# Retention and gated-MLP decoder step on 8 cores: ScalarE's keys placed ahead of the sample state's copy, and a reordered set of first loads

## The edit

On ScalarE the copy and the store of sample state g move from the end of step g to step g + 1, behind its keys and ahead of its normal. The first half of x gets a semaphore of its own, and the first projection waits for the second half only before its fifth matmul. The SP queue issues cos and sin once slab 0's last tile has landed (before: its first tile), and mask and kdec once slab 1 has (before: x of block 0 and slab 0). Slabs 3, 4 and 5 are issued at steps 5, 8 and 10 (before: 6, 7 and 8). In the stage of layer 0's output projection, the sample's own output and residual go two tiles earlier and VectorE's spatial set-up one tile later.

```diff
@@ tensor_program
                 if h == 0 and i == 0:
-                    pe.wait_ge(xT_ld[b], 32 if b == 0 else 16)
+                    pe.wait_ge(xh_ld if b == 0 else xT_ld[b], 16)
...
                 for k in range(8):
+                    if n == 0 and i == 0 and k == 4:
+                        pe.wait_ge(xT_ld[0], 16)
...
-                if tc == 10:
+                if tc == 8:
                     pe.wait_ge(strn_dve, strn_no[('g', 3)] + 1)
                     sample_out(0, gTs, 12, SPOS)
@@ scalar_program
                         if g > 0:
+                            sample_state(g - 1)
                             normal(g - 1)
                         gate(g)
                         state(g)
...
                     if n < NU and ia >= 4:
                         values(n, ia)
-                    if g >= 0:
-                        sample_state(g)
...
+            sample_state(NG - 1)
             normal(NG - 1)
...
-                if tc == 10:
+                if tc == 8:
                     sample_out_half(0)
@@ vector_program
-                if tc == 11:
+                if tc == 9:
                     sample_residual(0)
...
-                if tc == 9:
+                if tc == 10:
                     dve.tensor_scalar(wb8[:], wb8[:], 0.5, None, ALU.mult).then_inc(wb_dve, 1)
@@ gpsimd_program
             for hf in range(2):
-                pool.dma_start(out=XT[:, 0, 4 * hf:4 * hf + 4, :], ...).then_inc(xT_ld[0], 16)
+                pool.dma_start(out=XT[:, 0, 4 * hf:4 * hf + 4, :], ...).then_inc(xT_ld[0] if hf else xh_ld, 16)
...
-                    if g in (6, 7, 8):
-                        load_slab(g - 3)
+                    if g in (5, 8, 10):
+                        load_slab({5: 3, 8: 4, 10: 5}[g])
...
-                if tc == 11:
+                if tc == 9:
                     pool.wait_ge(smv_dve, 5)
@@ sync_program
-            sp.wait_ge(q0_ld[0], 16)
+            sp.wait_ge(q0_ld[3], 16)
             load_cs(0)
...
-            sp.wait_ge(xT_ld[0], 32)
-            sp.wait_ge(q0_ld[3], 16)
+            sp.wait_ge(slab_ld[1], 16)
             sp.dma_start(out=mask[:], in_=v3(di['mask16'], 4)).then_inc(cst_ld, 16)
             sp.dma_start(out=kdec[:], in_=di['kdec16']).then_inc(cst_ld, 16)
...
-                if tc == 8:
+                if tc == 7:
                     sp.wait_ge(sgt_pool, 4)
                     sp.dma_start(out=Rs[:], in_=di['xs']).then_inc(xs_ld, 16)
```

More of the change, by code:

```diff
@@ L202, in build_program @@
         xT_ld = [sem(f"xT_ld{b}") for b in range(NB)]
+        xh_ld = sem("xh_ld")
         q0_ld = [sem(f"q0_ld{i}") for i in range(4)]
@@ L1297, in gpsimd_program @@
             for hf in range(2):
-                pool.dma_start(out=XT[:, 0, 4 * hf:4 * hf + 4, :], in_=di['xT'][0][:, 4 * hf:4 * hf + 4, :]).then_inc(xT_ld[0], 16)
+                pool.dma_start(out=XT[:, 0, 4 * hf:4 * hf + 4, :], in_=di['xT'][0][:, 4 * hf:4 * hf + 4, :]).then_inc(xT_ld[0] if hf else xh_ld, 16)
             for t in range(1, 4):
```

## What the kernel has to compute

```python
def _retention_block(q, k, v, s0, lg):
    ...
    scores = jnp.einsum('bihd,bjhd->bhij', q, k) * decay[None]
    o = jnp.einsum('bhij,bjhe->bihe', scores, v)
    cross = jnp.exp((idx[:, None] + 1.0) * lg[None, :])
    o = o + jnp.einsum('bihd,bhde->bihe', q, s0) * cross[None, :, :, None]
    k_dec = k * jnp.exp((L - 1.0 - idx)[:, None] * lg[None, :])[None, :, :, None]
    s1 = jnp.exp(L * lg)[None, :, None, None] * s0 + jnp.einsum('bjhd,bjhe->bhde', k_dec, v)
    return o, s1

def _retention_mixer(x, s0, pos, w_in, gn_gain, w_out):
    h = x @ w_in
    q, k, v, g = jnp.split(h, [RET_QKW, 2 * RET_QKW, 2 * RET_QKW + RET_VW], axis=-1)
    q = _rotary(q..., pos)                       # cos and sin tables
    k = _rotary(k..., pos) * (RET_DK ** -0.5)
    ... # scan of _retention_block over chunks, normalise o per head
    y = (jax.nn.silu(g) * o) @ w_out
# prompt: s0 = 0;  sample: one token per sequence, s0 = state_ret (512 KB per sequence and head here)
```

## Where the time went without the edit

| | value |
|---|---|
| time, median of 3 runs | 1158.81 us (1157.89 to 1160.15) |
| time of the profiled execution | 1155.67 us |
| span of the profiled execution, slowest core (core 6) | 1153.7 us |
| spans of all cores | 1142.0 to 1153.7 us |
| TensorE matmul busy | 1077.3 us (93%) |
| VectorE busy | 777.3 us (67%) |
| GpSimd busy | 523.1 us (45%) |
| ScalarE busy | 450.4 us (39%) |

### Profiler output for the unedited kernel

How to read it: one execution, slowest core, us unless ns; L and a number is a source line. 1 busy time by engine, 2 the same in 40 slices (tenths; PEclk the granted TensorE clock), 3 DMA queues, 4 the chain that set the end, 5 groups by cost and what they waited for, 6 DMA issues and landing times.

```text
span 1153.7 us, 20680 instructions; the slowest of 8 cores (1142.0 to 1153.7 us)
## 1 busy us (share of the span) xinstructions
PE 1077.3 (93%) x5753; PEld 492.4 (43%) x5866; DVE 777.3 (67%) x1191; ACT 450.4 (39%) x665; POOL 523.1 (45%) x708
## 2 busy tenths in 40 slices
PE   3997898999899999999999989999999999999996
PEld 1343343444344444444444434444444444444443
DVE  1474676677676767676877866755567759655687
ACT  0454555556555555554432243333310233333200
POOL 4265556666576656674521220533332107534322
PEclk9899999999999999999999999999999999999998
DMA  9989997658775687679897469533345634922232
GB/s 148 217 195 206 232 238 201 202 178 185 225 207 184 171 235 178 197 189 255 263 252 245 146 123 199 117 74 74 73 78 173 130 68 72 187 55 57 75 115 108
DMA packets 72285, 188.28 MB, mean 163 GB/s; under 512 B 7104, under 2 KB 15648, under 8 KB 65728
## 3 DMA queue, kind: packets, MB, share of 16 engines
q0 software_dynamic: 8496, 54.66, 29.0%
q1 hardware_dynamic: 46272, 98.73, 28.1%
q10 hardware_dynamic: 17408, 33.56, 7.9%
HBM read 180.57 MB, written 61.01 MB: 209 GB/s over the span
## 4 chain that ended last, share of the span: by engine, by line
PE 70%; DMA 10%; DVE 6%; issue 6%; POOL 3%; ACT 2%; DVEq 0%; ACTq 0%; POOLq 0%; SPq 0%
PE ps L666 18%; PE ps L543 11%; PE ps L637 8%; PE ps L424 8%; PE ps L436 6%; PE ps L426 6%; DMA sb_stu<-st 3%; DMA sb_slab<-w 2%; DMA sb_lnb<-ln_bias 2%; PE ps L473 2%; PE ps L507 1%; PE ps L460 1%; PE ps L648 1%; PE ps L407 1%; DMA sb_gTi<-gscr 1%
## 5 line engine op out<-in xcount | busy, mean ns | idle before, releaser
L666 PE MATMUL ps<-sb_XT,sb_slab 128*128 128x512 bf16 x999 | 228.0, 379 | 2.6 <-DVE sb_tanh L1195 1.3
L666 PEld LDWEIGHTS ps<-sb_XT,sb_slab 128*128 128x128 bf16 x1024 | 97.7, 98 | 108.9 <-issue 1.7
L1402 POOL TENSOR_TENSOR sb_YT<-sb_gelu,sb_mixt 128x512 bf16<-128x512 f32 x64 | 81.2, 1269 | 134.3 <-DVE sb_mixt L1184 134.3
L424 PE MATMUL ps<-sb_XT,sb_slab 128*128 128x512 bf16 x503 | 120.9, 383 | 17.4 <-DMA sb_XT<-xT 15.2
L426 PE MATMUL ps<-sb_slab,sb_XT 128*128 128x512 bf16 x500 | 122.1, 386 | 5.2 <-DMA sb_slab<-w 4.0
L436 PE MATMUL ps<-sb_slab,sb_XT 128*128 128x512 bf16 x493 | 118.7, 383 | 1.2 <-issue 0.7
L927 DVE SCALAR_TENSOR_TENSOR sb_stu<-sb_stu,ps 128x1024 f32<-128x1024 f32 x64 | 78.1, 1220 | 60.9 <-PE ps L508 50.2
L725 ACT ACTIVATE sb_s1b<-sb_stu 128x1024 bf16<-128x1024 f32 x64 | 67.6, 1056 | 125.9 <-DVE sb_stu L927 125.9
L543 PE MATMUL ps<-sb_slab,sb_gTi 128*128 128x512 bf16 x499 | 112.7, 379 | 2.6 <-DMA sb_gTi<-gscr 1.9
L1283 POOL TENSOR_TENSOR sb_gt<-sb_on,sb_sg 128x512 bf16<-128x512 f32 x64 | 81.3, 1271 | 72.5 <-ACT sb_on L731 62.0
L637 PE MATMUL ps<-sb_slab,sb_XT 128*128 128x512 bf16 x500 | 111.9, 383 | 0.7 <-issue 0.2
(11 more groups left out here) (155 smaller groups left out, 1793.1 us busy)
## 6 DMA issues: line engine op xcount, KB each, us to landing
sb_slab<-w POOLq DMA_DIRECT2D x47, 1024.0 KB, 13.8
sb_stu<-st SPq DMA_DIRECT2D x64, 512.0 KB, 5.2
ss<-sb_stu ACTq DMA_DIRECT2D x64, 512.0 KB, 6.2
gscr<-sb_gTo SPq DMA_DIRECT2D x64, 128.0 KB, 5.7
sb_gTi<-gscr SPq DMA_DIRECT2D x16, 512.0 KB, 8.3
sb_R<-x SPq DMA_DIRECT2D x16, 512.0 KB, 7.8
x1scr<-sb_R SPq DMA_DIRECT2D x16, 512.0 KB, 6.5
sb_R<-x1scr SPq DMA_DIRECT2D x16, 512.0 KB, 4.1
```

Source lines behind the costliest of these rows:

```text
L424: ins = pe.matmul(pt, col[s % 6][:, i, k, :], XT[:, b, k, :], start=(k == 0), stop=(k == 7))
L666: ins = pe.matmul(pt, col[sl % 6][:, t, k, :], XT[:, 2 * hf + bl, k, :], start=(k == 0), stop=(k == 7))
L1402: pool.tensor_tensor(YT[:, 4 * u[1] + u[2], 512 * u[3]:512 * u[3] + 512], gelu[q % 3][:], mixt[q % 2][:], ALU.mult).then_inc(yt_pool, 1)
```

## Forecast, written ahead of the run

TensorE was taken to bound the kernel, with only its idle time, 76.4 us on the slowest core, to be won. Sum: 1158.8 - 6.5 (keys) - 6 (sample wait) + 4 (start) = 1150.3 us, range 1143 to 1156.5.

## Timing with the edit

Change in run time: +0.29%.

The changed kernel takes 1159.95 us, the median of 13 runs, against 1158.34 us for the kernel before in the runs beside it. The ratio of the fast runs is 1.0029, with a 95% interval of [1.0016, 1.0042]: slower by 0.29%, some 3.4 us. (A few executions of either kernel were disturbed; all ratios here leave them out, so ratios rather than medians are compared.) The profiled execution took 1163.42 us; its slowest core is now core 2, with a span of 1161.4 us, and the cores run from 1143.1 to 1161.4 us.

The account below looks back on a forecast made before the run.

Parts of the forecast that it names:

- the start: First projections: cos and sin landing at 31 to 34 us delay the fourth projection's bank and the values; plus 4 us.
- the sample wait: TensorE's wait for a VectorE update needing a state's load, at three slabs in three steps; spreading them: minus 6 us.
- the keys: ScalarE's keys hold up `update` eight times, 9.0 us; moving the sample's copy from in front of them: minus 6.5 us.
- The output stage: Layer 0's output projection: it shows no wait that the moved sample work would end; zero.
- The strongest way to the other side: Slower case: cos and sin cost 8 us, later state stores keep the sample wait, only keys gain; 1162 us, chance 0.09.

## Review

### Why the prediction was wrong

The forecast was 1150.3 us, 8.5 us faster; the measured ratio is 1.0029, some 3.4 us slower. The kernel is slower because of the start: cos and sin, issued behind slab 0's last tile, land so late that TensorE waits 15.1 us for a PSUM bank, and the first scores come at 48.6 instead of 40.8 us (mean of the cores). With cos and sin early again and all else as changed, the ratio goes from 1.0029 to 0.9985; the start's edits alone make the kernel before 0.54% slower (1.0054 [1.0037, 1.0071]). But most of the miss lies in the gains that did not come: minus 6 us was booked for the sample wait and minus 6.5 us for the keys, and alone these edits gave plus 1.2 and minus 2.4 us, while the start, booked at plus 4, gave plus 6.3.

**The start, plus 4 us.** The mechanism was told rightly: the fourth projection needs the bank that the first rotary products free, and these need sin. The term was mis-sized. It put the landing at 31 to 34 us from a load that took 13 us; on the slowest core the load took 15.0 us and the products began at 36.5. It also had the next matmuls, the values, begin at 34 to 37 us instead of 29.44, which is 5 to 8 us later, and still booked only 4; they began at 41.4 us on that core. What reached the first scores was 7.9 us, and the time 6.3 us, in the run with the start's edits alone. That transfers beside a queue full of weights crawl was to be read from the trace before already: 13 us from issue to use for 256 KB. The Trainium skill ("DMA: Bandwidth & Descriptors", section "Issuing engines are not separate DMA queues") says that DMAs from different issuing engines run on the same 16 DMA engines and interleave. The trace agrees: between 21 and 37 us the software queue held 85.2% of the engines' time and SP's queue 16.7%.

**The sample wait, minus 6 us.** The scores of a step wait for VectorE's update of a sample state, and that for the state's load. This step failed. Three slabs in three steps were taken as the cause and spreading them as the cure, but the next slab, at step 11, was not looked at: slab 5 at step 10 now comes one step ahead of it. Nor was the store: four buffers hold the states, and a load is issued only when the store of the state four before has landed, so two transfers in a row must fit between that store and the update that needs the load, some 27 us in the changed kernel. On its slowest core they took 16.5 and 20.9 us beside slabs 4 to 6, and TensorE waited 10.4 us. With the slab steps alone the ratio is 1.001 [0.9989, 1.0031], and a core that had no such wait before waited 13.6 us behind step 11. The wait moved and nothing was won.

**The keys, minus 6.5 us.** What was forecast of the keys holds: the waits for them fell from 9.0 to 1.6 us. Against the forecast, the normalised output did not stay ahead of TensorE: its waits rose from 2.8 to 6.3 us, and the bf16 copy of the state added 2.1. Even so, on a core with next to no sample wait the order looks worth 6 to 10 us, because most odd steps are also 0.3 us shorter, which was not foreseen; that the size fits there is in part luck. But the order alone made the kernel only 0.21% faster (0.9979 [0.9961, 0.9997]). The failed step is that the gain was added in full on the slowest core. The new order also issues each state's store later, 2.3 to 3.0 us after its update instead of 1.3 to 1.6, and so leaves less time for that store and the next load into its buffer. With the order alone the sample waits rose from 4.6 to 7.4 us (mean of the cores, one execution each), and the slowest core waited 15.1 us for one state. That the later store is the cause is likely but not shown: no run moved the store by itself.

**The sum.** The parts measured alone give plus 6.3, minus 2.4 and plus 1.2 us, together 5.1, against 3.4 us measured (1.9 to 4.9 by the interval); within their intervals they add up. That state loads take gains back is seen in the traces: with cos and sin early in the changed kernel the first scores come 8.4 us sooner, the sample waits rise from 5.2 to 10.4 us, and some 5 us reach the time. Where 20 of these loads bring an eighth of their bytes, no core has a sample wait, and cos and sin early are worth 0.76%, some 8.8 us. The difference between 5 and 8.8 us is itself within the noise.

**The output stage, zero.** Layer 1 is as before: from its first matmul to the end it takes 488.7 to 488.9 us after the change and 487.2 to 490.0 before. The stage that was edited, from the last scores to that matmul, is not quite as forecast: 108.4 us after and 106.1 before, as a mean of the cores. With ScalarE's order alone it takes 107.5 us, and the 2.1 us wait for the bf16 copy lies there. What is left for the stage's own edits is under 1 us, which is within the spread of the cores (107.4 to 109.1); they were not tried alone.

**The strongest way to the other side** was named: cos and sin crawling for 8 us, while later stores of the sample states delay their loads and the sample wait stays. That is much of what happened, and its chance was put far too low, at less than one in ten. That its sum, 1162 us or plus 3.5, meets the measured plus 3.4 is luck: it has the start at plus 8 and the keys at minus 6.5, where the runs gave 6.3 and minus 2.4.

Left open: why the cores differ so much in their sample waits (0.2 to 12.6 us in one execution), which decides the slowest core. How much the moved mask and the split first half of x do by themselves was not tried.

### What to carry to other kernels

Before moving a small first load behind large ones, find who needs it next, here through a PSUM bank, and compare its slack with the longest landing that the trace shows: here 256 KB took 15 us beside the weights. Where a stretch is limited by transfers, count every transfer in it, also those that the diff leaves alone, and do not add up gains of engines across it; what one wait gives, the next may take. Where a load reuses a buffer, add the store that must empty it first: here 16.5 us of store and 20.9 us of load stood against 27 us. Where cores differ, read the gain on the core that will be slowest then, not on the one that is slowest now.

### What the runs showed of the hardware

A long wait costs more than itself, by TensorE's clock. Windows of the changed kernel on core 2: before the sample wait, in it, behind it, and a step later (us, busy time by engine, granted clock, DMA share, GB/s):

```profile
136.00:140.00 4.00, 4.00 (x20) 1.65 (x19) 2.08 (x3) 2.43 (x4) 3.32 (x4) 1.00 1.00 175
141.00:151.00 10.00, 0.00 (x0) 0.00 (x0) 1.21 (x2) 0.41 (x1) 0.48 (x2) 0.68 1.01 239
151.50:155.00 3.50, 3.50 (x13) 1.42 (x12) 0.58 (x3) 2.31 (x3) 1.42 (x4) 0.53 0.82 189
160.50:162.50 2.00, 2.00 (x16) 0.93 (x13) 1.98 (x4) 1.44 (x2) 1.35 (x4) 1.00 0.54 73
```

In the columns, the number behind the last engine's busy time is the granted clock. The engine was idle for 10 us, the granted clock then stood near the lower of its two levels (0.53 of full speed; 1.2 of 2.4 GHz is the lower level), and eight matmuls took 3.46 us; a step later, at 1.00, the same eight took 1.89. The 15.1 us bank wait at the start shows the same: the eight matmuls behind it took 3.57 us, at a granted clock of 0.50 from 38 to 41.5 us.
